# Two of the four down chunks of a narrow item in full precision from the staged weights

## The chip, the cores and the metric

The kernel runs on one core of one Trainium2 chip. The metric is the device time of one execution in microseconds (us); lower is better. Engines are named as in the profile: PE is TensorE (PEld its weight loads), DVE is VectorE, ACT is ScalarE, POOL is GpSimd, SP is the queue that issues most DMAs.

## The reference

One decoder layer over 1024 tokens of width 1024: a recurrent branch and an attention branch, then a mixture of 32 experts, of which each token takes 4. The change lies in the experts:

```python
def expert_block(args):
    x_blk, e = args
    gu = x_blk @ w_gate_up[e] + b_gate_up[e]
    g = jnp.minimum(gu[:, :D_EXPERT], SWIGLU_LIMIT)
    u = jnp.clip(gu[:, D_EXPERT:], -SWIGLU_LIMIT, SWIGLU_LIMIT)
    act = (u + 1.0) * (g * jax.nn.sigmoid(SWIGLU_ALPHA * g))
    return act @ w_down[e] + b_down[e]
```

Everything is float32. Both products of an expert are 1024 wide in the contraction; gate and up have 2048 outputs, down has 1024.

## The kernel before

Stages A to D (projections, recurrence, attention, routing) end at about 597 us of the profiled span; stage E, the experts, is the rest. The routing sorts the 4096 token and expert pairs into **items**: one expert and up to 256 of its tokens, the tokens being the moving columns of the matmuls. An item runs in the code of its width class (`WIDTHS`: 256, 192, 184, 176 and so on down to 72), and the classes are run in the order `ORDER`, so that wide and narrow items alternate in small runs. Here there are 32 items: 16 wider than 128 columns, and 16 of at most 128 columns, called **slim** below. In order of time their widths are 184, 128 three times, 176, 120 three times, 168 three times, 112 four times, 160 four times, 104, 152 twice, 96, 144 three times, 88, 136 twice, 72 three times.

An item's weights are 12 **chunks** of 256 columns: chunks 0 to 7 alternate between gate and up, 8 to 11 are down. They arrive in six staging slots `w_st` of 2 MB (two chunks each; slots 4 and 5 hold down), issued by SP. To multiply in float16 without losing precision, each chunk is split in two: ACT writes `w_hi` = float16(weights) (`split_hi`, L1848), DVE writes `w_lo` = weights - `w_hi` (`split_lo`, L1963) and takes a maximum of part of it (`E_peak`). PE then makes three float16 matmuls for each of the 16 pairs of contraction block and output half: hi by hi, lo by hi, hi by lo (`split_chunk`, L2157 to L2160), 48 for a chunk. The split chunks stand in a ring of six (`RING`), four (`RI`) ahead of PE. The activation is split in the same way: DVE forms `product` (L2030), ACT `a_hi` (L1903), DVE `a_lo` (L2037).

The order on each engine is written out by hand. In the loop over `c` (0 to 7), DVE clips a gate or an up result, and splits chunk `c + 4`; after an odd `c` it does product and `a_lo` of pair `c // 2`. Then come `fold` (sums of the accumulated checks), the split of the next item's input (`x_part`, L1982) and its chunks 0 to 3. ACT follows in step: `silu`, `split_hi`, `a_hi`; then `x_part` 0 and 1, chunk 0 of the next item, `x_part` 2 and 3, and `y_bias` (L1895, which empties a down bank into `y_t`) alternating with chunks 1 to 3. After the last `y_bias` and `y_part` of an item stand a load of the Silu table (`warm`, L1912) and the split of chunk 4. PE runs the eight gate and up chunks, transposes half of the next item's rows, then waits for `a_s` (three of four `a_lo` done) and runs the first 6 of 8 contraction blocks of down chunks 0 and 1, the rest of chunk 0, eight transposes, the rest of chunk 1, then chunks 2 and 3. Chunk 2 waits until `y_bias(0)` has emptied its bank; transposes of `y_t` follow chunks 2 and 3. A following item's gate chunk 0 comes directly behind.

SP issues, for the item i in work, slots 2, 3, 4, 5 of item i+1 and then slots 0 and 1 of item i+2, each as soon as DVE has split both chunks of that slot. POOL gathers the rows of item i+2 and adds the results of item i-1 into the output by indirect DMAs. A third way to multiply, `whole_chunk`, is used only in the stage G that redoes the experts when a check fails (it does not here): one float32 matmul from `w_st` for each pair, 16 for a chunk.

## Time and profile before

| | |
|---|---|
| time, median of 3 runs | 1947.15 us (1944.9 to 1947.18) |
| time of the profiled execution | 1945.93 us, span 1944.2 us |
| mean granted TensorE clock over the span | 0.966 of full |
| busy share of the span | PE 90%, PEld 82%, DVE 80%, ACT 70%, POOL 22% |
| DMA, mean over the span | 247 GB/s |

Times in the trace are counted from the start of the span. A busy PE is no measure of its load, since each of its pipelined matmuls is recorded with its latency; the distance from one start to the next is what counts. Items are delimited by the start of their first gate matmul.

### The profile page before, as it was taken

Reading aid. Unit: us, or ns where it says so; the run is one execution under the profiler, and the core shown is the slowest. Engines: PE = TensorE matmul, PEld = TensorE weight load, DVE = VectorE, ACT = ScalarE, POOL = GpSimd, SP = SyncE. Lnnn points to the kernel's source line nnn. Section 1 sums busy time; section 2 is a strip of 40 time slices with the busy share of each in tenths; the row PEclk is TensorE's granted clock in tenths of the full one; section 3 lists DMA queues with packets and bytes.
Section 4 is the critical chain, followed back from the end, with each engine's and each line's share of the span. In section 5 each row is a group of like instructions: output and inputs, shape, how many; then the busy total and the mean of one; then the engine's idle time right before and its main releaser. Section 6 shows DMA issues by size and latency. Waiting matters only on the chain.

```text
span 1944.2 us, 56138 instructions
## 1 busy us (share of the span) xinstructions
PE 1755.9 (90%) x22750; PEld 1594.8 (82%) x22750; DVE 1562.9 (80%) x2906; ACT 1360.3 (70%) x1773; POOL 420.2 (22%) x303
## 2 busy tenths in 40 slices
PE   8999998979977989998999987999989889989773
PEld 6777756658857989988999887999989889989663
DVE  5543747764377899899988999988899999999997
ACT  6674428862116788787777888777787788878885
POOL 4010000001002232132212233222133233232323
PEclk9999989989978999999999999999999999999997
DMA  4211010014459899899998899998899999999991
GB/s 148 54 44 44 22 55 12 1 37 151 163 179 329 292 362 325 301 335 351 340 309 300 306 352 349 353 321 301 299 355 323 337 362 311 346 342 340 341 327 47
DMA packets 251437, 479.49 MB, mean 247 GB/s; under 512 B 17312, under 2 KB 38096, under 8 KB 251264
## 3 DMA queue, kind: packets, MB, share of 16 engines
q1 hardware_dynamic: 231040, 443.59, 63.2%
q0 software_dynamic: 20256, 33.94, 8.0%
q8 instruction: 98, 1.61, 0.4%
q14 instruction: 43, 0.35, 0.1%
HBM read 466.96 MB, written 47.19 MB: 264 GB/s over the span
## 4 chain that ended last, share of the span: by engine, by line
PE 27%; DVE 16%; issue 15%; ACT 10%; ACTq 1%; DVEq 0%; POOLq 0%; POOL 0%
DVE E_w_lo L1963 9%; ACT E_w_hi L1848 5%; PE E_p_d L2157 3%; PE E_p_d L2160 3%; PE E_p_d L2159 3%; PE E_p_g L2157 3%; PE E_p_g L2159 3%; PE E_p_g L2160 3%; PE E_p_u L2157 3%; PE E_p_u L2160 3%; PE E_p_u L2159 3%; ACT E_y_t L1895 3%; PE E_p_t L2115 2%; DVE E_up L2020 2%; DVE E_gate L2013 2%
## 5 line engine op out<-in xcount | busy, mean ns | idle before, releaser
L1963 DVE SCALAR_TENSOR_TENSOR E_w_lo<-E_w_st,E_w_hi 128x2048 f16<-128x2048 f32 x388 | 885.8, 2283 | 25.4 <-ACT E_w_hi L1848 25.4
L1848 ACT ACTIVATE E_w_hi<-E_w_st 128x2048 f16<-128x2048 f32 x388 | 740.5, 1909 | 25.7 <-PEq L1328 25.7
L2157 PE MATMUL E_p_d<-E_a_hi,E_w_hi 128*128 128x112 f16 (+13 forms) x2048 | 377.5, 227 | 90.6 <-DVE E_a_lo L2037 72.2
L2159 PE MATMUL E_p_d<-E_a_lo,E_w_hi 128*128 128x112 f16 (+13 forms) x2048 | 377.3, 227 | 0.0
L2160 PE MATMUL E_p_d<-E_a_hi,E_w_lo 128*128 128x112 f16 (+13 forms) x2048 | 377.2, 227 | 0.0
L2157 PE MATMUL E_p_g<-E_x_hi,E_w_hi 128*128 128x112 f16 (+13 forms) x2048 | 360.0, 222 | 15.5 <-issue 8.0
L2157 PE MATMUL E_p_u<-E_x_hi,E_w_hi 128*128 128x112 f16 (+13 forms) x2048 | 358.5, 221 | 7.8 <-DVE E_w_lo L1963 7.8
L2160 PE MATMUL E_p_g<-E_x_hi,E_w_lo 128*128 128x112 f16 (+13 forms) x2048 | 359.9, 222 | 1.5 <-issue 1.5
L2159 PE MATMUL E_p_g<-E_x_lo,E_w_hi 128*128 128x112 f16 (+13 forms) x2048 | 359.8, 222 | 1.5 <-issue 1.5
L2159 PE MATMUL E_p_u<-E_x_lo,E_w_hi 128*128 128x112 f16 (+13 forms) x2048 | 358.4, 221 | 0.1
L2160 PE MATMUL E_p_u<-E_x_hi,E_w_lo 128*128 128x112 f16 (+13 forms) x2048 | 358.4, 221 | 0.0
L2157 PEld LDWEIGHTS E_p_d<-E_a_hi,E_w_hi 128*128 128x128 f16 x2048 | 208.0, 102 | 102.8 <-DVE E_w_lo L1963 42.7
L1783 POOL DMA_INDIRECT out<-E_y_rows,E_idx_out x66 | 146.8, 2225 | 380.0 <-ACT E_y_rows L1865 363.3
L2157 PEld LDWEIGHTS E_p_g<-E_x_hi,E_w_hi 128*128 128x128 f16 x2048 | 200.9, 98 | 19.3 <-issue 10.5
L2159 PEld LDWEIGHTS E_p_d<-E_a_lo,E_w_hi 128*128 128x128 f16 x2048 | 208.1, 102 | 1.2
L2157 PEld LDWEIGHTS E_p_u<-E_x_hi,E_w_hi 128*128 128x128 f16 x2048 | 200.3, 98 | 10.5 <-DVE E_w_lo L1963 10.4
L2160 PEld LDWEIGHTS E_p_d<-E_a_hi,E_w_lo 128*128 128x128 f16 x2048 | 208.3, 102 | 0.0
L2160 PEld LDWEIGHTS E_p_g<-E_x_hi,E_w_lo 128*128 128x128 f16 x2048 | 201.1, 98 | 1.8 <-issue 1.7
L2159 PEld LDWEIGHTS E_p_g<-E_x_lo,E_w_hi 128*128 128x128 f16 x2048 | 201.1, 98 | 0.6
L2159 PEld LDWEIGHTS E_p_u<-E_x_lo,E_w_hi 128*128 128x128 f16 x2048 | 200.5, 98 | 0.6 <-issue 0.2
L2160 PEld LDWEIGHTS E_p_u<-E_x_hi,E_w_lo 128*128 128x128 f16 x2048 | 200.5, 98 | 0.0
L1903 ACT ACTIVATE E_a_hi<-E_up 128x320 f16<-128x320 f32 (+13 forms) x128 | 54.1, 423 | 135.3 <-DVE E_up L2030 135.3
(405 smaller groups left out, 3243.1 us busy)
## 6 DMA issues: line engine op xcount, KB each, us to landing
E_w_st<-in_w_gate_up SPq DMA_DIRECT2D x130, 2048.0 KB, 9.8
E_w_st<-in_w_down SPq DMA_DIRECT2D x64, 2048.0 KB, 10.4
A_w_st<-in_w_in SPq DMA_DIRECT2D x20, 512.0 KB, 3.9
A_x_rows<-in_x SPq DMA_DIRECT2D x8, 512.0 KB, 7.4
C_x_res<-in_x SPq DMA_DIRECT2D x8, 512.0 KB, 4.3
x_rows<-C_x SPq DMA_DIRECT2D x8, 512.0 KB, 5.1
out<-C_x SPq DMA_DIRECT2D x8, 512.0 KB, 5.8
h_rows<-C_h SPq DMA_DIRECT2D x8, 512.0 KB, 4.2
```

Source lines behind the costliest of these rows:

```text
L1783: pool.indirect_dma_start(a.out[0], bass.IndirectOffsetOnAxis(ap=idx_out[:, b:b + 1], axis=0), y_rows[:, b, :], None, bounds_check=token_m ...
L1848: act.activation(w_hi[r][:], staged(c), ACT.Copy, scale=SW).then_inc(hi_s if c < NG else down_hi_s, 1)
L1895: ins = act.activation(y_t[:, 2 * j + h, 0:w], p_d[j % 2][:, h, 0:w], ACT.Identity, bias=bias[:, 16 + 2 * j + h:17 + 2 * j + h], scale=1.0 ...
L1903: act.activation(a_hi[:, 2 * j:2 * j + 2, 0:w], up[j % 2][:, :, 0:w], ACT.Copy, scale=SA / S2).then_inc(act_hi_s, 1)
L1963: dve.scalar_tensor_tensor(out=w_lo[r][:], in0=staged(c), scalar=SW, in1=w_hi[r][:], op0=ALU.mult, op1=ALU.subtract, accum_out=total[:, c: ...
L2013: ins = dve.tensor_scalar(gate[j % 2][:, h, 0:w], p_g[j % 2][:, h, 0:w], bias[:, 2 * j + h:2 * j + h + 1], S1 * LIMIT, ALU.add, ALU.min)
L2020: ins = dve.tensor_scalar(up[j % 2][:, h, 0:w], p_u[j % 2][:, h, 0:w], bias[:, 8 + 2 * j + h:9 + 2 * j + h], S1 * (LIMIT + 1.0), ALU.add, ...
L2115: ins = pe.transpose(bank[:, q // 2, (q % 2) * P:(q % 2 + 1) * P], rows[:, g // 2, k * P:(k + 1) * P], m.ident[:])
L2157: pe.matmul(o_, wh, hi[:, k, 0:w], start=h == 0 and k == 0, stop=False, skip_group_check=True)
L2159: pe.matmul(o_, wh, lo[:, k, 0:w], start=False, stop=False, skip_group_check=True)
L2160: ins = pe.matmul(o_, wl, hi[:, k, 0:w], start=False, stop=k == KT - 1, skip_group_check=True)
```

## The change

In a slim item, down chunks 10 and 11 (the last two of four) are no longer split. PE multiplies them with `whole_chunk`, in float32 directly from staging slot 5, 16 instructions for a chunk instead of 48. For that the product is kept in float32 in a new buffer `a_slim`, beside its two halves, in the place of the wide `a_hi` and `a_lo`; `y_bias` takes another scale for these chunks. ACT and DVE leave out the two splits; ACT then counts up the semaphores of the missing splits after the last down chunk, and DVE those of the missing maxima. Since slot 5 is now free only when PE has finished the item, SP issues its load after those of slots 0 and 1 of item i+2, for items of every width.

```diff
--- before.py
+++ after.py
@@ -1595,6 +1595,9 @@
         a_f = at("a_f", [P, KT, CHUNK], F32, o * KIB)
         if fast:
             a_hi, a_lo = (at(n, [P, KT, CHUNK], F16, (o + 4 * i) * KIB) for i, n in enumerate(("a_hi", "a_lo")))
+            a_slim = at("a_slim", [P, KT, P], F32, o * KIB)
+            a_slim_hi, a_slim_lo = (at(n, [P, KT, P], F16, (o + 4 + 2 * i) * KIB)
+                                    for i, n in enumerate(("a_slim_hi", "a_slim_lo")))
         rows = at("rows", [P, NB, D], F32, 144 * KIB)
         y_t = at("y_t", [P, KT, CHUNK], F32, 152 * KIB)
         y_rows = at("y_rows", [P, NB, D], F32, 160 * KIB)
@@ -1641,6 +1644,12 @@
         def ring(c):
             return c % RING
 
+        def n_split(w):
+            return (NP if w > P else NP // 2) if fast else 0
+
+        def parts_of(w):
+            return (a_hi, a_lo) if w > P else (a_slim_hi, a_slim_lo)
+
         EARLY = 2
 
         def border(eng, v):
@@ -1729,18 +1738,17 @@
                     sp.wait_ge(lo_s, NG * i + NG + 4)
                     load(e_later, 1)
 
-                def load_down(i, e_next):
-                    sp.wait_ge(down_lo_s, NP * i + 2)
-                    load(e_next, 4)
-                    sp.wait_ge(down_lo_s, NP * i + 4)
-                    load(e_next, 5)
+                def load_down(i, e_next, half):
+                    sp.wait_ge(down_lo_s, NP * i + 2 * half + 2)
+                    load(e_next, 4 + half)
 
                 if fast:
                     with sp.Fori(0, n_items - 1) as i:
                         e_next = expert(sp, i + 1)
                         load_up(i, e_next)
-                        load_down(i, e_next)
+                        load_down(i, e_next, 0)
                         load_later(i)
+                        load_down(i, e_next, 1)
                 else:
                     with sp.Fori(0, n_items - 1) as i:
                         e_next = expert(sp, i + 1)
@@ -1891,16 +1899,20 @@
                         if j == 0:
                             act.wait_ge(bias_s, i + 1)
                         act.wait_ge(d_mm, NP * i + j + 1)
+                        if fast and j == NP - 1 and n_split(w) < NP:
+                            act.sem_inc(down_hi_s, NP - n_split(w))
+                            act.sem_inc(down_lo_s, NP - n_split(w))
                         for h in range(2):
                             ins = act.activation(y_t[:, 2 * j + h, 0:w], p_d[j % 2][:, h, 0:w], ACT.Identity,
                                                  bias=bias[:, 16 + 2 * j + h:17 + 2 * j + h],
-                                                 scale=1.0 / SW / SA if fast else 1.0 / S2)
+                                                 scale=1.0 / SW / SA if j < n_split(w) else 1.0 / S2)
                         ins.then_inc(yt_s, 1)
 
                     def activated_hi(j):
 
                         act.wait_ge(act_s, NP * i + j + 1)
-                        act.activation(a_hi[:, 2 * j:2 * j + 2, 0:w], up[j % 2][:, :, 0:w], ACT.Copy, scale=SA / S2
+                        src = up[j % 2][:, :, 0:w] if w > P else a_slim[:, 2 * j:2 * j + 2, 0:w]
+                        act.activation(parts_of(w)[0][:, 2 * j:2 * j + 2, 0:w], src, ACT.Copy, scale=SA / S2
                                        ).then_inc(act_hi_s, 1)
 
                     def next_hi(c):
@@ -1916,8 +1928,9 @@
                         if fast:
                             if c >= RING - RI:
                                 act.wait_ge(gu_mm, NG * i + c - (RING - RI) + 1)
-                            act.wait_ge(w_in[slot(c + RI)], 16 * (i + 1))
-                            split_hi(c + RI, ring(c + RI))
+                            if c + RI < NG + n_split(w):
+                                act.wait_ge(w_in[slot(c + RI)], 16 * (i + 1))
+                                split_hi(c + RI, ring(c + RI))
                             if c % 2 == 1:
                                 activated_hi(c // 2)
                         else:
@@ -2027,15 +2040,18 @@
                         dve.wait_ge(up_s, FREE + NP * i + j + 1)
                         if j == 0:
                             dve.wait_ge(d_mm, NP * i)
-                        dve.scalar_tensor_tensor(out=up[j % 2][:, :, 0:w] if fast else a_f[:, 2 * j:2 * j + 2, 0:w],
+                        to = a_slim if fast else a_f
+                        dve.scalar_tensor_tensor(out=up[j % 2][:, :, 0:w] if fast and w > P else to[:, 2 * j:2 * j + 2, 0:w],
                                                  in0=up[j % 2][:, :, 0:w],
                                                  scalar=S1 * (1.0 - LIMIT), in1=gate[j % 2][:, :, 0:w],
                                                  op0=ALU.max, op1=ALU.mult).then_inc(act_s if fast else a_s, 1)
 
                     def activated_lo(j):
                         dve.wait_ge(act_hi_s, NP * i + j + 1)
-                        dve.scalar_tensor_tensor(out=a_lo[:, 2 * j:2 * j + 2, 0:w], in0=up[j % 2][:, :, 0:w],
-                                                 scalar=SA / S2, in1=a_hi[:, 2 * j:2 * j + 2, 0:w],
+                        src = up[j % 2][:, :, 0:w] if w > P else a_slim[:, 2 * j:2 * j + 2, 0:w]
+                        hi, lo = parts_of(w)
+                        dve.scalar_tensor_tensor(out=lo[:, 2 * j:2 * j + 2, 0:w], in0=src,
+                                                 scalar=SA / S2, in1=hi[:, 2 * j:2 * j + 2, 0:w],
                                                  op0=ALU.mult, op1=ALU.subtract).then_inc(a_s, 1)
 
                     for c in range(NG):
@@ -2047,7 +2063,10 @@
                             product(j)
                         if fast:
                             cc = c + RI
-                            split_lo(NG * i + cc + 1 if cc < NG else NP * i + cc - NG + 1, cc, ring(cc))
+                            if cc < NG + n_split(w):
+                                split_lo(NG * i + cc + 1 if cc < NG else NP * i + cc - NG + 1, cc, ring(cc))
+                            else:
+                                dve.sem_inc(down_peak_s, 1)
                             if c % 2 == 1:
                                 activated_lo(j)
                     if fast:
@@ -2188,13 +2207,13 @@
                         turn_rows(i + 1, g, lambda: pe.wait_ge(y_rows_s, FREE + NP * i + 1 + g))
 
                     def down(j, k0=0, k1=KT):
-                        if fast:
-                            split_chunk(NG + j, p_d[j % 2], a_hi, a_lo, k0, k1)
+                        if j < n_split(w):
+                            split_chunk(NG + j, p_d[j % 2], *parts_of(w), k0, k1)
                         else:
-                            whole_chunk(NG + j, p_d[j % 2], a_f, k0, k1)
+                            whole_chunk(NG + j, p_d[j % 2], a_slim if fast else a_f, k0, k1)
 
                     def down_lo_sy(j):
-                        if fast:
+                        if j < n_split(w):
                             pe.wait_ge(down_lo_s, NP * i + j + 1)
                         else:
                             pe.wait_ge(w_in[slot(NG + j)], 16 * (i + 1))
```

On DVE, in the class of 112 columns, from `c` = 5 to the fold (chunk 9 comes from slot `E_w_st_5394`, chunks 10 and 11 from `E_w_st_5395`; line numbers are those of the file that the row is from). Before:

```order
L1963 SCALAR_TENSOR_TENSOR E_w_lo_5863,E_total<-E_w_st_5394,E_w_hi_5857 128x2048
L1957 TENSOR_REDUCE E_peak<-E_w_hi_5857 128x1
L2037 SCALAR_TENSOR_TENSOR E_a_lo<-E_up_5876,E_a_hi 128x2x112
L2013 TENSOR_SCALAR E_gate_5875<-E_p_g,E_bias 128x112 x2
L1963 SCALAR_TENSOR_TENSOR E_w_lo_5864,E_total<-E_w_st_5395,E_w_hi_5858 128x2048
L1957 TENSOR_REDUCE E_peak<-E_w_hi_5858 128x1
L2020 TENSOR_SCALAR E_up_5877<-E_p_u,E_bias 128x112 x2
L2027 REGISTER_ALU
L2030 SCALAR_TENSOR_TENSOR E_up_5877<-E_up_5877,E_gate_5875 128x2x112
L1963 SCALAR_TENSOR_TENSOR E_w_lo_5865,E_total<-E_w_st_5395,E_w_hi_5859 128x2048
L1957 TENSOR_REDUCE E_peak<-E_w_hi_5859 128x1
L2037 SCALAR_TENSOR_TENSOR E_a_lo<-E_up_5877,E_a_hi 128x2x112
```

Now, at the same place:

```order
L1976 SCALAR_TENSOR_TENSOR E_w_lo_5863,E_total<-E_w_st_5394,E_w_hi_5857 128x2048
L1970 TENSOR_REDUCE E_peak<-E_w_hi_5857 128x1
L2053 SCALAR_TENSOR_TENSOR E_a_slim_lo<-E_a_slim,E_a_slim_hi 128x2x112
L2026 TENSOR_SCALAR E_gate_5878<-E_p_g,E_bias 128x112 x2
L2033 TENSOR_SCALAR E_up_5880<-E_p_u,E_bias 128x112 x2
L2040 REGISTER_ALU
L2044 SCALAR_TENSOR_TENSOR E_a_slim<-E_up_5880,E_gate_5878 128x2x112
L2053 SCALAR_TENSOR_TENSOR E_a_slim_lo<-E_a_slim,E_a_slim_hi 128x2x112
```

Two splits of 2048 columns and two maxima are gone from DVE between the last clips; nothing else moved there.

On PE, the end of a slim item of 112 columns. Before, chunks 2 and 3 are 48 rows each; the last of chunk 2 and the first of chunk 3:

```order
L2157 MATMUL E_p_d<-E_a_hi,E_w_hi_5858 128x112
L2159 MATMUL E_p_d<-E_a_lo,E_w_hi_5858 128x112
L2160 MATMUL E_p_d<-E_a_hi,E_w_lo_5864 128x112
L2124 REGISTER_ALU
L2130 MATMUL E_p_t<-ident,E_y_t 128x128 x2
L2157 MATMUL E_p_d<-E_a_hi,E_w_hi_5859 128x112
L2159 MATMUL E_p_d<-E_a_lo,E_w_hi_5859 128x112
```

Now all of chunks 2 and 3:

```order
L2219 REGISTER_ALU
L2188 MATMUL E_p_d<-E_a_slim,E_w_st_5395 128x112 x16
L2143 REGISTER_ALU
L2149 MATMUL E_p_t<-ident,E_y_t 128x128 x2
L2188 MATMUL E_p_d<-E_a_slim,E_w_st_5395 128x112 x16
L2143 REGISTER_ALU
L2149 MATMUL E_p_t<-ident,E_y_t 128x128 x2
```

32 float32 matmuls stand where 96 float16 ones stood; their stationary operand is read from slot 5 itself.

On SP, the end of the loop over items (`E_w_st_5390` and `5391` are slots 0 and 1, `5394` and `5395` slots 4 and 5). Before:

```order
L1697 DMA E_w_st_5394<-in_w_down 128x8x512
L1735 REGISTER_ALU
L1697 ISA
L1697 DMA E_w_st_5395<-in_w_down 128x8x512
...
L1697 DMA E_w_st_5390<-in_w_gate_up 128x8x512
L1729 REGISTER_ALU
L1697 ISA
L1697 DMA E_w_st_5391<-in_w_gate_up 128x8x512
```

Now:

```order
L1706 DMA E_w_st_5394<-in_w_down 128x8x512
...
L1706 DMA E_w_st_5390<-in_w_gate_up 128x8x512
L1738 REGISTER_ALU
L1706 ISA
L1706 DMA E_w_st_5391<-in_w_gate_up 128x8x512
L1742 REGISTER_ALU
L1706 ISA
L1706 DMA E_w_st_5395<-in_w_down 128x8x512
```

The load of slot 5 moved behind those of slots 0 and 1.

## Rows read from the trace of the kernel before

**Rows 1.** The page's costliest groups: count, busy us and mean ns.

```profile
L1963 DVE SCALAR_TENSOR_TENSOR E_w_lo<-E_w_st,E_w_hi 128x2048 f16<-128x2048 f32 x388 | 885.8, 2283 | 25.4 <-ACT E_w_hi L1848 25.4
L1848 ACT ACTIVATE E_w_hi<-E_w_st 128x2048 f16<-128x2048 f32 x388 | 740.5, 1909 | 25.7 <-PEq L1328 25.7
```

**Rows 2.** Windows of slim items (stretch, us, busy by engine, PEclk, DMA share, GB/s).

```profile
651.30:770.90 119.60, 109.95 (x1814) 106.96 (x1813) 112.42 (x206) 98.24 (x121) 37.70 (x21) 0.99 0.99 345
818.80:937.10 118.30, 105.69 (x1814) 103.01 (x1812) 111.31 (x205) 97.25 (x121) 37.05 (x21) 0.97 1.00 348
1075.00:1230.50 155.50, 134.40 (x2418) 130.50 (x2416) 147.84 (x274) 128.91 (x161) 48.98 (x28) 0.97 1.00 350
1406.80:1444.70 37.90, 32.42 (x607) 31.13 (x605) 35.85 (x67) 31.38 (x41) 11.41 (x7) 0.95 1.02 353
1529.10:1566.50 37.40, 29.05 (x606) 27.66 (x606) 35.51 (x68) 31.00 (x41) 11.14 (x7) 1.00 1.03 354
1690.30:1728.30 38.00, 30.11 (x605) 28.64 (x604) 35.54 (x68) 31.28 (x42) 11.22 (x7) 0.91 1.02 353
1810.10:1884.90 74.80, 52.69 (x1210) 49.77 (x1210) 69.82 (x136) 61.58 (x80) 22.11 (x13) 0.91 0.99 350
```

**Rows 3.** Windows, two single items: of 112 columns and of 160.

```profile
1191.10:1230.50 39.40, 34.10 (x606) 32.95 (x603) 37.67 (x70) 32.75 (x41) 12.80 (x8) 0.96 0.99 349
1230.50:1274.60 44.10, 43.50 (x608) 43.27 (x609) 40.24 (x73) 34.80 (x43) 11.59 (x8) 1.00 0.91 316
```

**Rows 4.** Timeline of DVE in the item from 1191.1: start, us.

```profile
1196.68 2.29 DVE L1963 SCALAR_TENSOR_TENSOR E_w_lo<-E_w_st,E_w_hi 128x2048 f16<-128x2048 f32 x1 [0.85 <-ACT E_w_hi L1848]
...
1215.01 0.57 DVE L2013 TENSOR_SCALAR E_gate<-E_p_g,E_bias 128x112 f32<-128x112 f32 x2
1215.50 2.28 DVE L1963 SCALAR_TENSOR_TENSOR E_w_lo<-E_w_st,E_w_hi 128x2048 f16<-128x2048 f32 x1
```

**Rows 5.** Timeline of PE, first down matmul (128, 112, 112, 72 columns).

```profile
674.81 0.22 PE L2157 MATMUL E_p_d<-E_a_hi,E_w_hi 128*128 128x128 f16 x1
...
1098.09 0.21 PE L2157 MATMUL E_p_d<-E_a_hi,E_w_hi 128*128 128x112 f16 x1 [2.19 <-DVE E_a_lo L2037]
...
1215.24 0.21 PE L2157 MATMUL E_p_d<-E_a_hi,E_w_hi 128*128 128x112 f16 x1 [3.31 <-DVE E_a_lo L2037]
1215.29 0.21 PE L2159 MATMUL E_p_d<-E_a_lo,E_w_hi 128*128 128x112 f16 x1
...
1832.77 0.19 PE L2157 MATMUL E_p_d<-E_a_hi,E_w_hi 128*128 128x72 f16 x1 [3.67 <-DVE E_a_lo L2037]
```

**Rows 6.** Timeline of ACT at the end of the item from 1191.1.

```profile
1219.11 1.07 ACT L1854 ACTIVATE E_x_hi<-E_p_t 128x512 f16<-128x512 f32 x2
...
1224.19 0.59 ACT L1895 ACTIVATE E_y_t<-E_p_d,E_bias 128x112 f32<-128x112 f32 x2
...
1231.37 0.64 ACT L1895 ACTIVATE E_y_t<-E_p_d,E_bias 128x112 f32<-128x112 f32 x2
...
1233.80 1.89 ACT L1848 ACTIVATE E_w_hi<-E_w_st 128x2048 f16<-128x2048 f32 x1
```

**Rows 7.** Timeline of PE in stages B and C, float32 matmuls.

```profile
338.94 1.75 PE L863 MATMUL B_p_o<-B_probs_t,v 128*64 128x128 f32 x28
...
487.32 1.87 PE L1284 MATMUL C_p_l<-C_w_router,C_h2t 128*128 128x32 f32 x16
489.02 0.48 PE L1252 MATMUL C_p_o<-wo_hi,C_mix_hi 128*128 128x512 f32 x1
```

**Rows 8.** Windows of 3.4 us with a halved clock.

```profile
1215.50:1218.90 3.40, 3.40 (x41) 3.40 (x39) 3.37 (x8) 2.28 (x3) 0.00 (x0) 0.50 1.05 387
1840.20:1843.60 3.40, 2.92 (x36) 2.71 (x36) 3.40 (x5) 2.84 (x5) 1.19 (x2) 0.50 1.05 385
```

**Rows 9.** One load issued at 1729.49 (us to landing), and the split of chunk 10 on ACT.

```profile
E_w_st<-in_w_gate_up SPq DMA_DIRECT2D x1, 2048.0 KB, 8.0
...
1750.36 1.90 ACT L1848 ACTIVATE E_w_hi<-E_w_st 128x2048 f16<-128x2048 f32 x1
```

## The prediction

> **What bounds the kernel now.** I read the page's costliest groups first, then windows cut at the items, then the timelines of single engines. The 388 splits on DVE and the 388 on ACT are the largest groups of their engines, at 2283 and 1909 ns each [rows 1]. The windows have, after the stretch, its length, then the busy time of PE, PEld, DVE, ACT and POOL (with counts), the granted clock, the DMA share and GB/s; they run from the first gate matmul of an item to that of the next. In a wide item PE is busy for 43.50 of 44.10 us and DVE for 40.24 [rows 3]: PE sets the pace. In the slim item before it DVE is busy for 37.67 of 39.40, PE for 34.10 [rows 3]. The seven stretches of rows 2 hold 15 of the 16 slim items, by class 128, 120, 112 (3, 3, 4 items), 104, 96, 88 and 72 (1, 1, 1, 2): the length hardly follows the width (39.9 us for 128 columns, 37.4 for 72), since DVE's twelve splits are as long in each [rows 2]. The 16th has the end of the program behind it. PE stands still for 3.31 us before its first down matmul, for DVE's a_lo [rows 5]. So slim items are bound by DVE, wide ones by PE, and a gain can come from slim items only.
>
> **What goes.** Per slim item DVE loses two splits, which lie back to back with its other work: 2 x 2.28 = 4.56 us [rows 1, 4]; their small maxima overlap with the splits. ACT loses 2 x 1.91 = 3.8 us [rows 1]. If DVE alone set the pace, 16 x 4.56 = 73 us would be saved. It does not, as the following shows.
>
> **What comes: the float32 matmul.** No float32 matmul of 128 by 128 with 72 to 128 moving columns is in the trace. The nearest: the router's, 8 instructions of 32 moving columns, stand as 16 records from 487.32 to 489.02, so 1.70 / 8 = 0.213 us each [rows 7]. Stage B's, with 64 stationary and 128 moving columns, run in pairs side by side: 28 records in 1.75 us less the last one's 0.27, so 14 pairs of records at 0.107, or 0.214 for one instruction of two records, while a load of 2 x 64 columns goes on beside it [rows 7]. One with few moving columns and one with 128 cost the same, so I take 0.22 for all slim widths, with bounds 0.213 and, if the weight load did not overlap at all, 0.4 (two records, each 0.107 for the load and 0.107 x 112/128 = 0.093 for the moving columns). A chunk is 16 x 0.22 = 3.5 us. The float16 chunk is 48 x 0.049 = 2.35 us at 112 columns [rows 5] and, in proportion to the columns, 2.7 at 128 and 1.6 at 72. PE therefore gains 1.6 to 3.8 us of work per item, just where DVE loses some.
>
> The Trainium skill (FP8 and Floating Point Precision, TensorE Precision Notes) says true FP32 takes four passes through the array; for 112 columns alone that would be 4 x 47 = 0.19 us, an estimate, which the router's row contradicts as a floor: at 32 columns it costs 0.213, so something other than the moving columns sets it there. By 0.19 the two chunks would be 0.9 us shorter per item.
>
> **The new chain of a slim item.** I put time 0 at PE's first down matmul, which waits for DVE's third a_lo; up to there the two orders are alike. Then, at 112 columns:
> - DVE clips and multiplies pair 3 without a split between (gate 0.5, up 0.6, product 0.4; the gate's row and the 2.28 behind it that falls out are in rows 4): product done at about +1.3, where it was at +3.6.
> - ACT: a_hi, two x_hi (1.07) to +2.8, chunk 0 of the next item (1.91) to +4.7, the other two x_hi, for which PE has transposed by +5.0 (84 matmuls x 0.049 and 8 transposes x 0.11), to +5.9, first y_t (0.6) to +6.6 [rows 1, 6].
> - PE waits for this y_t, then chunk 2, two transposes, chunk 3, two transposes: 2 x (3.5 + 0.25) = 7.6. The item ends at +14.5 with small gaps (+14.8 at 128 columns, where the transposes come later).
> - Behind it ACT, from the last y_t through the table load to the end of the split of chunk 4, needs 1233.80 + 1.89 - 1231.37 = 4.3 us [rows 6]. DVE starts its split of that chunk there, and from 1196.68 to 1215.24 it runs 18.5 us without a pause to the point 0 of the next item [rows 4, 5].
>
> So the round closes over ACT, DVE and PE at 14.5 + 4.3 + 18.5 = 37.3 us. I take the distance from an item's start to point 0 from the items behind a wide one, where DVE starts without a delay: 674.81 - 651.3 = 23.5 at 128 columns, 1098.09 - 1075.0 = 23.1 at 112, 1832.77 - 1810.1 = 22.7 at 72, and the others in between [rows 2, 5]. Against rows 2: three of 128, 3 x (23.5 + 14.8) = 114.9 for 119.6; three of 120, 3 x 37.8 for 118.3; four of 112, 4 x 37.6 for 155.5; 37.5 for 37.9; 37.4 for 37.4; 37.3 for 38.0; two of 72, 2 x 37.2 for 74.8; and the last, by its shorter front, about 1. Gains of 4.7, 4.9, 5.1, 0.4, 0, 0.7, 0.4 and 1: 17 us.
>
> **What this loses.** (a) Semaphore counts now stand as instructions of ACT and DVE; no row shows their price. Between 0 and 0.2 us an item, I take 0.1: 1.6 us. (b) The clock. Behind PE's pause of 3.31 us the granted clock falls to half (1.2 of 2.4 GHz) for 3.4 us [rows 5, 8]; the class means below 1.00 show it in six of the seven stretches [rows 2]. Before, PE had slack for it; now PE is on the path. At half clock 3.4 us of matmuls lose 1.7, of which 0.5 is covered by the wait for y_t at 112 columns: 1.2 x about 3 of 4 items = 3.6. At 72 and 88 columns a second such stretch comes 7 us behind the first [rows 8], now in the float32 chunks: 3 x 1.1 = 3.3, part of it lying on pauses. (c) The load of slot 5. A load lands 8.0 us after issue on an idle queue [rows 9], the next ones 2.10 MB / 387 GB/s = 5.4 apart [rows 8]. Issued third, from 1729.5 on, slot 5 would land at 1729.5 + 8.0 + 2 x 5.4 = 1748.3, and with the rows' scatter between (1 to 3 us) at 1749 to 1751; ACT splits chunk 10 at 1750.36 [rows 9]. In wide items of 136 to 152 columns it is about just in time; I take 1 us in all, bounds 0 and 10. In slim items chunk 10 is first read by PE some 30 us into the item: hidden. A DMA queue that gets 6 x 5.4 = 32.3 us of loads and 3 to 4 of rows in 37.4 us stays short of full.
>
> Sum: 17 - 1.6 - 3.6 - 3.3 - 1 = 7.5, rounded 8 us. On the profiled execution's 1945.93 us that is 1938; the median of the runs is 1.2 higher, so 1939.
>
> **Rivals.**
> - *DVE's relief counts in full* (0.08): if the wait for y_t and PE's chunks hid elsewhere, 73 us less, 1874; with half of it, 1910. Against it: PE has only 5 us of slack in 39.4 [rows 3], and at 112 columns the float32 chunks take 2.3 us of it.
> - *Nothing is won* (0.19): PE's longer chunks give back what DVE saves, 1944 to 1950. For it: at 72 to 104 columns my sum is already near zero, and (b) and (c) need only be twice as large.
> - *The halved clock decides* (0.16): the pauses before down and before chunk 2 halve the clock in each of the 13 items of 120 columns and less, and in their float32 chunks too: 13 x (1.2 + 1.7) = 38 us against 17 - 1.6 won, so 22 us slower, 1969. It decides from 1.2 us an item. The float32 chunks pay it in full, since nothing covers them.
> - *Weight load in series* (0.04): at 0.4 a chunk takes 6.4 us, 5.8 more an item, 93 us in all, so 2032. The Trainium skill (TensorE: Matmul & The Clock Gate, Part 3, The mechanism) has such a rule: weight loads overlap matmuls in flight only when the row group differs. Rows 5 speak against it: at 0.049 a matmul of 112 columns leaves no time for a load in series.
>
> **How the numbers follow.** The forecast case, a gain of 4 to 25 us, has 0.53, with its own range 1924 to 1943. Below 1924 lies 0.08, above 1952 about 0.13. So the range is 1923 to 1954. About 0.2% (3.9 us) is what a measurement of this kernel can tell from no change. Faster: 0.53 + 0.08 = 0.61; same 0.19; slower 0.16 + 0.04 = 0.20.
>
> **What would show it.** DVE in slim items busy for about 33 us, no longer the bound; float32 records at 0.11 apart; chunk 2 waiting for y_t, the last y_t starting at once behind the last down matmul; slim items of about 37.5 us at all widths; wide items unchanged. The prediction is wrong if float32 records are 0.2 apart, if the clock halves in chunks 2 and 3 of most slim items, or if ACT waits for slot 5 in wide ones.

## The result, and the profile after

The changed kernel takes 1919.3 us (median of 4 runs, 1917.01 to 1922.69), the kernel before 1946.03 (4 runs, 1941.15 to 1947.18): a ratio of 0.9869, 95% interval 0.9846 to 0.9892, so 21 to 30 us faster. The prediction said 1939 (1923 to 1954): right in direction, too small by about 20 us, and just below its range. The profiled execution took 1922.69 us (span 1920.9), 23.2 less than the one before. In what follows, sums are made on the two profiles; the profiled execution of the changed kernel is the slowest of its four, so they account for 23.2 us of the 26.7 between the medians.

The page's groups of the splits, and the new group of float32 matmuls (from the groups by line), answer to [rows 1]:

```profile
L1976 DVE SCALAR_TENSOR_TENSOR E_w_lo<-E_w_st,E_w_hi 128x2048 f16<-128x2048 f32 x356 | 813.0, 2284 | 29.0 <-ACT E_w_hi L1856 28.9
L1856 ACT ACTIVATE E_w_hi<-E_w_st 128x2048 f16<-128x2048 f32 x356 | 679.8, 1910 | 25.6 <-PEq L1328 24.8
```

32 splits are gone from each engine, and the mean of the others is the same. The windows have, after the stretch, its length, then the busy time of PE, PEld, DVE, ACT and POOL, the granted clock, the DMA share and GB/s. The windows of the slim classes, cut as in [rows 2], and two single items, of 112 and of 160 columns, as in [rows 3]:

```profile
652.80:767.30 114.50, 112.29 (x1718) 111.11 (x1717) 100.28 (x190) 87.65 (x115) 37.93 (x21) 1.00 1.02 360
815.20:928.20 113.00, 107.49 (x1719) 106.31 (x1718) 99.95 (x190) 87.09 (x115) 37.72 (x21) 1.00 1.03 365
1066.00:1216.20 150.20, 138.44 (x2291) 136.90 (x2290) 132.20 (x253) 115.49 (x153) 47.72 (x28) 0.99 1.02 363
1392.50:1430.80 38.30, 34.37 (x573) 33.85 (x573) 33.30 (x64) 28.93 (x39) 10.17 (x7) 0.96 1.02 361
1515.20:1553.20 38.00, 33.01 (x574) 32.35 (x574) 33.37 (x65) 28.70 (x39) 10.13 (x7) 0.96 1.02 361
1675.90:1713.50 37.60, 31.39 (x573) 30.72 (x573) 33.22 (x65) 28.81 (x40) 12.34 (x7) 0.95 1.01 360
1795.20:1867.40 72.20, 55.73 (x1145) 53.74 (x1145) 64.40 (x128) 56.57 (x78) 25.18 (x14) 0.98 1.02 363
1179.10:1216.20 37.10, 34.18 (x575) 33.80 (x573) 32.90 (x64) 28.81 (x38) 12.50 (x7) 1.00 1.03 364
1216.20:1260.30 44.10, 43.53 (x611) 43.29 (x609) 38.72 (x70) 33.93 (x42) 8.81 (x7) 1.00 0.90 317
```

The slim stretches are shorter by 5.1, 5.3, 5.3, -0.4, -0.6, 0.4 and 2.6 us, 17.7 together. The single slim item has 4.2 us of DVE idle (37.10 less 32.90). The single wide item takes what it took. The 16 wide items together take 706.6 us for 706.3, by the starts of their items; four of them moved and cancel: the first, of 184 columns, from 54.2 to 55.7, one of 144 from 41.8 to 40.7, and the two of 136 from 40.9 and 40.8 to 40.1 and 41.7. The last item, with the program's end behind it, runs from 1867.4 to 1920.9: 53.5 us where it was 59.3 (1884.9 to 1944.2). 17.7 and 5.8 are 23.5: all of the difference, within 0.3.

PE in the down phase of two items, of 112 columns (first, from 1164.93) and of 72, answers to [rows 5]: what a row waited for stands in brackets.

```profile
1164.93 0.21 PE L2176 MATMUL E_p_d<-E_a_slim_hi,E_w_hi 128*128 128x112 f16 x1 [2.18 <-DVE E_a_slim_lo L2053]
...
1171.42 3.80 PE L2188 MATMUL E_p_d<-E_a_slim,E_w_st 128*128 128x112 f32 x32 [0.73 <-ACT E_y_t L1906]
1175.05 0.38 PE L2149 MATMUL E_p_t<-ident,E_y_t 128*128 128x128 f32 x2
1175.27 3.72 PE L2188 MATMUL E_p_d<-E_a_slim,E_w_st 128*128 128x112 f32 x32
...
1179.05 0.21 PE L2176 MATMUL E_p_g<-E_x_hi,E_w_hi 128*128 128x112 f16 x1
...
1202.07 0.21 PE L2176 MATMUL E_p_d<-E_a_slim_hi,E_w_hi 128*128 128x112 f16 x1 [2.19 <-DVE E_a_slim_lo L2053]
...
1817.80 0.19 PE L2176 MATMUL E_p_d<-E_a_slim_hi,E_w_hi 128*128 128x72 f16 x1 [3.68 <-DVE E_a_slim_lo L2053]
...
1823.59 3.76 PE L2188 MATMUL E_p_d<-E_a_slim,E_w_st 128*128 128x72 f32 x32 [1.21 <-ACT E_y_t L1906]
1827.18 0.38 PE L2149 MATMUL E_p_t<-ident,E_y_t 128*128 128x128 f32 x2
...
1831.15 0.20 PE L2176 MATMUL E_p_g<-E_x_hi,E_w_hi 128*128 128x72 f16 x1
...
1853.28 0.19 PE L2176 MATMUL E_p_d<-E_a_slim_hi,E_w_hi 128*128 128x72 f16 x1 [3.68 <-DVE E_a_slim_lo L2053]
```

A float32 chunk is 32 records; from its first to the transposes behind it 3.63 us pass at 112 columns (1175.05 - 1171.42) and 3.59 at 72 (1827.18 - 1823.59), so 0.113 us a record, and 0.226 a matmul, at both widths. The round that the prediction closed over three engines (from PE's first down matmul in one item to that in the next) stands here as it was written: from the first down matmul to the item's end 1179.05 - 1164.93 = 14.1 us; from there to the end of ACT's split of chunk 4 the row below gives 1181.57 + 1.89 - 1179.05 = 4.4; DVE, which starts its split of chunk 4 there, needs 1202.07 - 1183.46 = 18.6 to the next first down matmul. Sum 37.1. At 72 columns the same three are 13.4, 4.4 (1833.61 + 1.89 - 1831.15) and 17.8: 35.5.

ACT at the end of the items, answering to [rows 6]:

```profile
1179.19 0.60 ACT L1906 ACTIVATE E_y_t<-E_p_d,E_bias 128x112 f32<-128x112 f32 x2 [1.17 <-PE E_p_d L2188]
...
1181.57 1.89 ACT L1856 ACTIVATE E_w_hi<-E_w_st 128x2048 f16<-128x2048 f32 x1
...
1833.61 1.89 ACT L1856 ACTIVATE E_w_hi<-E_w_st 128x2048 f16<-128x2048 f32 x1
```

The last y_t follows directly on PE's last down matmul, as forecast.

### The profile page after: what moved, and what is told of

Its sections match the earlier page's. It is cut to its first block, busy times and chain, and to the rows that moved or that the text cites. A ratio compares the mean times of both kernels' runs of the same rounds, so it can differ in the third digit from the quotient of the medians.

```text
span 1920.9 us, 55050 instructions
## 1 busy us (share of the span) xinstructions
PE 1778.9 (93%) x22238; PEld 1626.4 (85%) x22238; DVE 1493.5 (78%) x2810; ACT 1303.0 (68%) x1741; POOL 413.4 (22%) x303
## 4 chain that ended last, share of the span: by engine, by line
PE 40%; issue 11%; DVE 10%; ACT 7%; ACTq 0%; DVEq 0%; POOLq 0%; POOL 0%
PE E_p_d L2188 6%; DVE E_w_lo L1976 5%; PE E_p_d L2176 4%; PE E_p_d L2179 4%; PE E_p_d L2178 4%; PE E_p_g L2176 3%; PE E_p_g L2178 3%; PE E_p_g L2179 3%; PE E_p_u L2176 3%; PE E_p_u L2179 3%; PE E_p_u L2178 3%; ACT E_w_hi L1856 3%; PE E_p_t L2134 2%; ACT E_y_t L1906 2%; DVE E_up L2033 1%
## 5 line engine op out<-in xcount | busy, mean ns | idle before, releaser
L1976 DVE SCALAR_TENSOR_TENSOR E_w_lo<-E_w_st,E_w_hi 128x2048 f16<-128x2048 f32 x356 | 813.0, 2284 | 29.0 <-ACT E_w_hi L1856 28.9
L1856 ACT ACTIVATE E_w_hi<-E_w_st 128x2048 f16<-128x2048 f32 x356 | 679.8, 1910 | 25.6 <-PEq L1328 24.8
L2176 PE MATMUL E_p_d<-E_a_hi,E_w_hi 128*128 128x160 f16 (+6 forms) x1024 | 211.2, 232 | 11.5 <-ACT E_y_t L1906 8.4
L2178 PE MATMUL E_p_d<-E_a_lo,E_w_hi 128*128 128x160 f16 (+6 forms) x1024 | 211.2, 232 | 0.0
L2179 PE MATMUL E_p_d<-E_a_hi,E_w_lo 128*128 128x160 f16 (+6 forms) x1024 | 211.1, 232 | 0.0
L1773 POOL COPY E_idx_in<-rows_in 128x2 uint32 (+1 forms) x33 | 28.5, 864 | 499.8 <-PE E_p_t L2134 499.5
L2188 PE MATMUL E_p_d<-E_a_slim,E_w_st 128*128 128x112 f32 (+6 forms) x1024 | 120.2, 276 | 12.7 <-ACT E_y_t L1906 12.7
L2188 PEld LDWEIGHTS E_p_d<-E_a_slim,E_w_st 128*128 128x128 f32 x1024 | 116.8, 192 | 14.7 <-issue 14.7
L1895 ACT ACTIVATE E_gate<-E_gate 128x320 f32<-128x320 f32 (+13 forms) x128 | 54.0, 422 | 94.8 <-DVE E_gate L2026 94.2
```

Of the source, the lines that this page charges most:

```text
L1773: pool.tensor_copy(idx_in[:], m.rows_in[:, bass.ds(i * NB, NB)]).then_inc(idx_s, 1)
L1856: act.activation(w_hi[r][:], staged(c), ACT.Copy, scale=SW).then_inc(hi_s if c < NG else down_hi_s, 1)
L1895: act.activation(gate[j % 2][:, :, 0:w], gate[j % 2][:, :, 0:w], ACT.Silu, scale=ALPHA / S1).then_inc(silu_s, 1)
L1976: dve.scalar_tensor_tensor(out=w_lo[r][:], in0=staged(c), scalar=SW, in1=w_hi[r][:], op0=ALU.mult, op1=ALU.subtract, accum_out=total[:, c: ...
L2176: pe.matmul(o_, wh, hi[:, k, 0:w], start=h == 0 and k == 0, stop=False, skip_group_check=True)
L2178: pe.matmul(o_, wh, lo[:, k, 0:w], start=False, stop=False, skip_group_check=True)
```

## The experiments

Each ran beside the kernel before on the same chip; the medians of before were 1943.45 us (e1 to e4), 1944.43 (e5 to e8) and 1945.05 (e9 to e12).

**e1: float32 on PE, the splits kept.** In the changed kernel the conditions that leave out the splits are set to true, ACT's counting up of the missing semaphores to false, and slot 5's load also waits for PE's last down matmul (cuts in the diffs are marked by three dots).

```diff
-                        if fast and j == NP - 1 and n_split(w) < NP:
+                        if False:
...
-                            if c + RI < NG + n_split(w):
+                            if True:
...
-                            if cc < NG + n_split(w):
+                            if True:
...
+                        sp.wait_ge(d_mm, NP * i + 4)
                         load_down(i, e_next, 1)
```

> The changed kernel, but ACT and DVE still split chunks 10 and 11 of slim items (nobody reads them), and the load of slot 5 also waits for the item's last down matmul. It prices the float32 chunks alone. Theory A (the round over ACT, DVE and PE of the prediction): before, ACT turned to the last y_t 1.4 us after PE was done, so of the 2.3 us that float32 adds at 112 columns (1.6 at 128, 3.8 at 72) about 1 us an item shows, 10 to 25 us in all: 1956 to 1971. Theory B (PE's added work is paid in full wherever it lies): 16 x 2.6 = 42 us, about 1988. Theory C (float32 chunks are free): 1946.

Measured: 1981.66 us (ratio 1.022, 1.0182 to 1.0259). While DVE keeps its splits, the float32 matmuls cost 38 us, near theory B's 42 and above all of theory A. The 38 hold two other things that this run doesn't part: the load order, and the clock, which stood halved (at 1.2 of 2.4 GHz) for 67.6 us of the 15 slim items before the last one, for 44.4 in the kernel before (by the granted clock of their windows).

**e2: the relief alone.** PE runs the 48 float16 matmuls of chunks 10 and 11 in slim items on what the ring happens to hold.

```diff
-                        if j < n_split(w):
+                        if fast:
                             split_chunk(NG + j, p_d[j % 2], *parts_of(w), k0, k1)
                         else:
-                            whole_chunk(NG + j, p_d[j % 2], a_slim if fast else a_f, k0, k1)
+                            whole_chunk(NG + j, p_d[j % 2], a_f, k0, k1)
```

> The changed kernel, but down chunks 2 and 3 of slim items are multiplied as 48 float16 matmuls each, on whatever split chunks 4 and 5 left in the ring, so two chunks of the output of slim items are wrong. It prices what DVE and ACT lose without the float32 chunks. Theory A: the round closes over PE, so it shortens by 2 x (3.5 - 2.35) = 2.3 us at 112 columns (1.6 at 128, up to 3.8 at 72), 37 us below the changed kernel, 1883, unless loads stop it: six loads and the rows take some 36 us of DMA an item, which would leave 1895 to 1905. Theory B (ACT and DVE alone set the slim items since the change): no change against 1919.

Measured: 1902.85 us (0.9797, 0.9781 to 0.9813), as theory A has it where loads stop it. By the two ratios, the float32 matmuls cost 14 us on top of the relief (0.9869 - 0.9797). Three wide items behind a slim one grow (43.7 us for 42.2 at 152 columns); in these three, ACT waits 5.1 us for slot 5. Slim items of 96 to 104 columns come down to 34.0 and 34.4 at a DMA share of 1.03 and 1.04, so the loads don't set the 37.1 us of the changed kernel.

**e3: the load order alone,** on the kernel before.

```diff
-                        load_down(i, e_next)
+                        load_down(i, e_next, 0)
                         load_later(i)
+                        load_down(i, e_next, 1)
```

> The kernel before with only the load of slot 5 moved behind those of slots 0 and 1 of the item after. Theory A (slot 5 lands just in time): 1946, within 4 us. Theory B (ACT waits for slot 5 in wide items of 136 to 152 columns, or a gain from other loads landing earlier): over 4 us away, ACT's split of chunk 10 then idle before it for a DMA.

Measured: 1957.44 us (1.0078, 1.0061 to 1.0095), 14 us slower, so theory B by its size, but not at its place: the slim items grow, while of the wide ones only the first (by 0.8 us) and one of 136 columns (by 1.1) do. Its waits on ACT have a row that neither the kernel before nor the changed one has (line, releaser: us in total, times, longest):

```profile
ACT E_w_hi L1847 <- DMA E_w_st<-in_w_down: 19.7, 21, 2.1
```

ACT's split of chunk 10 waits for slot 5, 17.4 of the 19.7 us in slim items. The changed kernel doesn't pay this, for its slim items split nothing from slot 5.

**e4: matmuls in PE's pause.** In the changed kernel, eight matmuls of 512 columns ahead of the first down chunk.

```diff
+                    if fast and w <= 120:
+                        for _ in range(8):
+                            pe.matmul(p_d[0][:].rearrange("p a n -> p (a n)"), m.ident_b[:],
+                                      m.ident_b[:].unsqueeze(1).to_broadcast([P, 4, P]), start=True, stop=True)
                     pe.wait_ge(a_s, NP * i + 3)
```

> The changed kernel with 8 bfloat16 matmuls of 512 columns (0.216 us each at full clock, 1.7 us in all) in PE's pause before the first down matmul of items of up to 120 columns. In the changed kernel's trace the clock fell in 5 of the 13 such items (11, 19, 22, 26, 30). Theory A (the halved clock costs 1.2 us where it falls, so 5 to 6 us in all): the granted clock stays full there, 1913 to 1915. Theory B (the fall is covered by the wait for y_t, so the clock costs nothing): 1919 with a full clock. Theory C (the filler is too short to hold the clock): falls as before, 1919.

Measured: 1916.62 us (0.9865, 0.9833 to 0.9897), no gain over the changed kernel that its interval can tell, so the time decides between none of the theories; the windows do. Windows of the first item of 112 columns, of the one of 104, of the second of 72, and of a stretch in the latter:

```profile
1065.30:1102.50 37.20, 36.01 (x583) 34.62 (x582) 33.30 (x64) 29.03 (x39) 12.51 (x7) 1.00 1.04 365
1390.00:1426.60 36.60, 34.35 (x582) 32.97 (x582) 33.19 (x64) 28.85 (x39) 12.63 (x7) 1.00 1.04 365
1824.30:1864.70 40.40, 33.95 (x583) 31.63 (x581) 33.02 (x65) 28.16 (x39) 12.91 (x7) 0.87 1.03 368
1855.40:1864.50 9.10, 9.10 (x45) 9.10 (x45) 5.81 (x8) 3.49 (x5) 3.47 (x2) 0.50 0.96 340
```

The first two had a fall of the clock in the changed kernel and took 38.8 (1066.0 to 1104.8) and 38.3 us: a fall costs 1.6 and 1.7. The filler is too long for 120 columns, where PE's pause is 1.1 us (38.1 us for 37.6). In the third the clock fell all the same, from 1854.4 on: behind a wait of 1.2 us for y_t ahead of the first float32 chunk, through the rest of that chunk and all of the second. It takes 40.4 us there, for 36.3 in the changed kernel, which is most of what the filler saved elsewhere.

**e5 to e7: the relief taken back, engine by engine.** The changed kernel, in which DVE (e5), ACT (e6) or both (e7) run an operation as long as a split in the place of each of the two that were left out, on buffers that nobody else uses then.

```diff
+        junk = at("junk", [P, 1], F32, 202 * KIB + 768)
...
                             else:
+                                dve.scalar_tensor_tensor(out=w_lo[ring(cc)][:], in0=y_t[:], scalar=SW,
+                                                         in1=w_hi[ring(cc - 2)][:], op0=ALU.mult, op1=ALU.subtract,
+                                                         accum_out=junk[:, 0:1])
                                 dve.sem_inc(down_peak_s, 1)
...
+                            else:
+                                act.activation(w_hi[ring(c + RI)][:], y_t[:], ACT.Copy, scale=SW)
```

> The changed kernel, in which DVE alone gets its two operations of 2048 columns back in each slim item, at the places of the splits of chunks 10 and 11; they read and write buffers that nothing else uses at that time, so that neither a load nor ACT is waited for, and the output stays right. Theory A: the round of a slim item closes over DVE, so 4.56 us of DVE time come back on the path and slim items take what they take where only the float32 matmuls were added (40 to 42 us), less the waits for slot 5 there: 1960 to 1975 us; the last item's end, which hangs on DVE alone, grows by 4.5 to 5 us (53.5 to 58). Theory B: it was ACT's relief that paid, and DVE has slack by now: 1920 to 1930 us. Theory C, the size that the prediction gave to the relief (a gain of 17 us before charges): 1936 us.

> The changed kernel, in which ACT alone gets its two operations of 2048 columns back, with no load waited for. Theory A: ACT is on the path between PE's first down matmul and chunk 2, which waits for the first y_t; with the two splits ACT's first x_hi stood 2 us later in the kernel before, so y_t comes up to 2 us later: 1935 to 1955 us, with the wait for y_t at 2 to 3 us in place of 0.9. Theory B: ACT has 7 to 8 us of idle time in a slim item, which takes the 3.8 us: 1917 to 1924 us. The last item's end stays at 53.5 us by both.

> The changed kernel with both DVE's and ACT's two operations of 2048 columns back: what is left against the kernel before is the float32 matmuls and the order of the loads, without the wait for slot 5. Theory A (the waits for slot 5 are what the load order costs, 11.7 us of them in the run with the float32 matmuls alone): 1965 to 1975 us, against 1981.66 there. Theory B (the reliefs add up, each on a path of its own): above 1985 us. Theory C (the late load costs by its transfers and not by the wait): 1980 us as there.

Measured: e5 1979.73 us (1.0169, 1.0149 to 1.0188), e6 1925.89 (0.9903, 0.9886 to 0.9919), e7 1989.2 (1.0235, 1.0218 to 1.0252). By the ratios, DVE's two operations are worth 58 us beside the float32 matmuls (1.0169 - 0.9869), ACT's 7. So e5 is theory A's in kind, 5 us above its range, and e6 lies 2 us above theory B's. Part of the 58 is the clock. In the 15 slim items ahead of the last one it stood halved for 74.5 us in e5 and for 17.1 in the changed kernel, and half of the difference, 29 us, is the most that this can have cost PE. Where the clock held, an item of 112 columns is 3.1 us longer in e5; the one of 88 and the second of 72, where stretches of 17 and 20 us at the halved clock begin, are 9.3 and 9.9 longer. An item of 112 columns in e5, e6 and e7, one row of each, where the changed kernel has 37.1:

```profile
1126.20:1166.40 40.20, 34.77 (x574) 33.90 (x573) 37.20 (x68) 28.90 (x38) 12.45 (x7) 1.00 0.94 335
```

```profile
1139.00:1176.80 37.80, 34.52 (x574) 33.81 (x572) 32.77 (x64) 32.18 (x40) 13.05 (x7) 1.00 1.01 362
```

```profile
1122.40:1162.60 40.20, 34.78 (x575) 33.90 (x573) 37.35 (x68) 32.51 (x40) 12.46 (x7) 1.00 0.95 335
```

e5 has the length of e7 here, without any of ACT's load: the round closes over DVE. (That execution of e7 was its fastest, 1980.11 us; the others took 1988 to 1993, and no profile shows where. By its median e7 is 71 us above the changed kernel, for 65 of e5 and e6 together, which is what theory B of e7 says; only the profiled execution speaks against it.) The waits for y_t, which theory A of e6 spoke of, grew from 12.7 to 14.4 us in all, not by 2 us each. In e7 the waits for slot 5 are down to one of 0.4 us, and it is no faster than e1, so e1's 11.7 us of such waits cost nothing: theory A of e7 fell there. The last item with the program's end is 56.7 us long in e5, 55.2 in e6, 53.5 in the changed kernel: DVE's splits make it 3.2 longer, though the clock stood halved there for longer too, and ACT's 1.7, where both theories of e6 had nothing.

**e8, e9: the first y_t earlier,** in the changed kernel and in the one before.

```diff
+                    if fast:
+                        y_bias(0)
                     for g in range(2, 2 * NB):
                         x_part(i + 1, g)
-                    y_bias(0)
+                    if not fast:
+                        y_bias(0)
```

> The changed kernel with the first y_bias ahead of x_part 2 and 3 on ACT, in items of all widths. Theory A: PE's wait for y_t ahead of chunk 2 (0.9 to 1.4 us in slim items, 0.7 in wide ones) is on the path and vanishes: 16 x 0.9 + 14 x 0.7 = 24 us, so 1893 to 1900 us. Theory B: in slim items it only moves, since DVE's x_lo and the next item's splits come later by as much: wide items alone gain, 1908 to 1912 us. Theory C: ACT now waits for chunk 0 of down before it takes x_part 2, and is late for all that follows: 1920 to 1935 us.

> The kernel before, with the first y_bias ahead of x_part 2 and 3 on ACT in all items. Theory A: its slim items are bound by DVE, so PE's wait for y_t there costs nothing, and only the 15 wide items gain 0.7 us each: 1932 to 1936 us with slim items as long as before. Theory B: slim items gain the same 0.8 us as in the changed kernel, since the wait lies on a round that PE, ACT and DVE close together: 1918 to 1924 us. Theory C: ACT's x_hi come later and DVE with them, slim items longer: above 1940 us.

Measured: e8 1902.55 us (0.9782, 0.9765 to 0.9798), e9 1927.77 (0.9906, 0.9889 to 0.9924): 17 us each against the kernel that it is made from, and each between the ranges of its theories A and B. Wide items lose 0.7 us in both (45.3 for 46.0 at 168 columns). Of e8, two items of 112 columns and one of 160, and the first rows of PE's waits. Of y_t one wait of 0.2 us is left; the changed kernel has the two rows shown last:

```profile
1131.50:1169.40 37.90, 35.71 (x575) 35.45 (x573) 33.08 (x64) 28.80 (x38) 9.82 (x7) 0.95 1.01 361
1169.40:1205.60 36.20, 34.02 (x575) 33.76 (x573) 32.77 (x64) 28.70 (x38) 12.36 (x7) 1.00 1.02 366
1248.90:1292.30 43.40, 43.40 (x611) 43.32 (x610) 39.31 (x70) 34.05 (x43) 8.44 (x7) 1.00 0.91 320
```

```profile
PE E_p_d L2179 <- DVE E_a_slim_lo L2056: 32.7, 13, 3.7
PE E_p_u L2179 <- DVE E_w_lo L1979: 5.9, 6, 1.3
```

```profile
PE E_p_d L2188 <- ACT E_y_t L1906: 12.7, 16, 1.2
PE E_p_d L2176 <- ACT E_y_t L1906: 8.4, 15, 0.6
```

A slim item gains 0.9 (36.2 for 37.1) where the clock holds, so the wait was on the round. But the clock now falls in three of the four items of 112 columns, where it fell in one, and takes the gain back. In e9 the slim items together gain 6 us, half of what theory B gives, by the starts of their items, while the clock stood halved for longer in them (58.0 us for 44.4).

**e10: the filler in the kernel before,** in items of up to 112 columns.

```diff
+                    if fast and w <= 112:
+                        for _ in range(8):
+                            pe.matmul(...)
                     pe.wait_ge(a_s, NP * i + 3)
```

> The kernel before, with eight matmuls of 512 columns in PE's pause ahead of down, in items of up to 112 columns, so that the clock does not fall there. Theory A (the prediction's: before, PE has slack for a halved clock): no change, 1941 to 1947 us. Theory B: the round of a slim item runs through PE's down phase before the change too, so each of its 11 or so falls cost 0.7 to 1.5 us, and part of the change's gain is that it has fewer of them: 1928 to 1937 us.

Measured: 1947.72 us (12 runs; 1.0011, 1.0 to 1.0023): no gain, as the prediction had it. It is not a clean test: the fall at the first down matmul is gone, but later pauses then halve the clock. The first and the second item of 112 columns:

```profile
1073.90:1111.90 38.00, 34.09 (x615) 32.20 (x614) 35.54 (x67) 31.35 (x41) 11.29 (x7) 1.00 1.02 349
1111.90:1151.60 39.70, 35.28 (x614) 33.41 (x612) 37.26 (x70) 32.33 (x41) 12.38 (x8) 0.96 0.99 353
```

The first takes the 38.0 us that it took with a fall: there the halved clock was indeed covered. The kernel before shows the same by itself. Its second item of 112 columns had a fall, its third had none, and they take 39.06 and 39.05 us by their starts:

```profile
1113.00:1152.00 39.00, 33.85 (x606) 32.93 (x604) 37.26 (x70) 32.35 (x41) 12.39 (x8) 0.96 1.01 357
1152.00:1191.10 39.10, 32.41 (x607) 31.48 (x605) 37.37 (x70) 32.45 (x41) 12.49 (x8) 1.00 0.98 347
```

It doesn't hold for every fall: the second item of 128 columns takes 39.7 us without one before, and 40.4 with a late one here, in an item that e10 doesn't change.

**e11: one chunk in float32.**

```diff
-            return (NP if w > P else NP // 2) if fast else 0
+            return (NP if w > P else NP - 1) if fast else 0
```

> The changed kernel with chunk 11 alone in float32; chunk 10 is split by ACT and DVE as before, from slot 5. Theory A: the late load of slot 5 costs only where a slim item splits from it, so here half of the gain without the load order (about 19 us) meets the 14 us of the load order alone: 1935 to 1942 us, and ACT waits for slot 5. Theory B: the gain is proportional to the chunks and the load hidden: 1930 to 1933 us. Theory C: the gain comes with the first split taken from DVE, since PE is the bound from there on: 1918 to 1925 us.

Measured: 1936.63 us (0.9956, 0.994 to 0.9972), a third of the gain, as theory A has it, and the wait for slot 5 is back:

```profile
ACT E_w_hi L1856 <- DMA E_w_st<-in_w_down: 21.9, 20, 2.8
```

**e12: earlier y_t, and the filler at up to 112 columns:** the edits of e8 and e10 in the changed kernel.

> The changed kernel with the first y_bias ahead of x_part 2 and 3, and the eight matmuls in PE's pause in items of up to 112 columns alone. Theory A: each of the ten or so falls of the clock that the profile with the early y_bias shows costs 1.4 to 1.7 us on the path, and the filler fits into the pause: 1887 to 1893 us. Theory B: a filler costs what it saves (5 us in the earlier run, within its interval): 1897 to 1903 us.

Measured: 1888.74 us (1886.86 to 1893.0; 0.9706, 0.9692 to 0.9721), theory A: by the ratios some 32 us below the changed kernel and 15 below e8. Its four items of 112 columns, and the two of 72:

```profile
1055.30:1200.00 144.70, 143.14 (x2322) 138.11 (x2321) 131.37 (x253) 114.93 (x153) 49.74 (x28) 1.00 1.04 371
...
1768.30:1838.10 69.80, 58.26 (x1162) 53.59 (x1162) 63.42 (x129) 56.69 (x78) 25.89 (x15) 1.00 1.02 365
```

The clock is whole in all 15 slim items, which take 543.7 us together, for 553.7 in e8 and 563.8 in the changed kernel. What is next shows too: ACT waits 8.4 us, in 6 places, for slot 5 in wide items.

## Why the prediction was right in direction and too small

The mechanism was right: slim items were bound by DVE, the new round goes over all three engines, PE's float32 chunks cost 3.6 us (forecast 3.5), wide items stay in sum. The step that failed is the gain of 17 us, the first term of the sum 17 - 1.6 - 3.6 - 3.3 - 1 = 7.5: it measured 30.7 (17.3 + 7.6 + 5.8, below) before the 7.2 us that the clock takes, where the profiles give 23.2 in all. Term by term:

- **The last item, "by its shorter front, about 1": 5.8.** The largest error in a single item. I counted its front alone. The front, up to the first down matmul, is 2.2 us shorter (22.1 for 24.3, and 22.0 in e5, so it isn't DVE's relief that shortens it). Behind it the chain that ended last runs over DVE: its splits of a next item's chunks that is never run, then the final sums. There DVE's relief shows nearly in full: from the first down matmul to PE's last ones 16.4 us pass, for 20.5 before and 20.4 in e5; what follows is 0.7 shorter in e5 than in the changed kernel, so that e5 is 3.2 longer in all.
- **The rounds of 104 to 72 columns, 37.5 to 37.2: 36.6 to 35.2.** The largest error in sum. I took 14.5, 4.3 and 18.5 us from an item of 112 columns for all widths, and changed only the front. At 72 the first and the last are 13.4 and 17.8, since PE's chunks 0 and 1, DVE's clips and products and ACT's y_t all shrink with the columns. Without the falls of the clock (36.6, 36.5 and 36.3 from e4's items, 35.9 from the changed kernel's own, and 35.2 as an estimate for the last from 36.3 less the 1.1 that its slower matmuls cost) these five items gain 7.6 us; I had 1.5: 6.1 more. At 96 columns, where neither the item before nor that of e4 had a fall, 0.9 us are gained (37.4 to 36.5) and I had none. At the other widths the items before had falls, and what these cost there no run shows.
- **The rounds of 128 to 112: 38.3, 37.8, 37.6; measured 38.1, 37.6, 37.1.** These ten items gain 15.7 us, 17.3 without their one fall of the clock; I had 14.7: 2.6 more.
- **(a) semaphore counts, 1.6:** nothing is left in the sum for them. No run priced them alone.
- **(b) the clock, 6.9:** about right in size, wrong in form. I had 1.2 us in three of four items and a second fall at 72 and 88. In this execution it fell in five slim items, at 112 (once), 104, 96, 88 and 72 (once), and never a second time: 1.6 us and, in the other four, 1.7, 1.5, 1.3 and 1.1, so 7.2. That 6.9 meets 7.2 is luck. At 112 columns I had 0.5 of a fall's 1.7 us covered by the wait for y_t, and next to nothing was.
- **(c) the load of slot 5, 1:** 0 here. Its place was wrong: I looked for it in wide items, where e3 shows 2.3 us of waits; it is slim items that can't afford it, and these no longer split from slot 5. e11, which does, pays again.

The differences are 4.8 + 6.1 + 2.6 + 1.6 - 0.3 + 1 = 15.8, and 7.5 + 15.8 = 23.3, for 23.5 measured.

Of the rivals, *the relief counts in full* fell with e2: even with PE's work unchanged 41 us are won, not 73. *Nothing is won* took my gain near zero at the narrow widths, and fell with it. *The halved clock decides* fell: where it falls it costs 1.1 to 1.7 us, but it fell in 5 of the 13 items, once in each. PE's pause shrank too (3.31 to 2.19 us at 112 columns), but that it is why the clock held is not shown: behind the same 2.2 us it fell in three of four such items in e8, and before it held once behind 3.31. *Weight load in series* fell: 0.226 us a matmul, near the lower bound. That bound was itself read low: in the trace the router's records start 0.112 us apart, so 0.223 a matmul at 32 columns. The Trainium skill (FP8 and Floating Point Precision, TensorE Precision Notes) gives four passes for true FP32; here 32, 72 and 112 columns cost nearly the same, so something other than the passes sets the price at these widths.

One rival the prediction set aside by taking PE to have slack for the clock before, and it is settled at 112 columns alone: that part of the gain is the clock falling less often. It stood halved for 44.4 us of the 15 slim items before the last one, and for 17.1 now. Half of the difference, 13.7 us, bounds it from above; at 112 columns a fall at the first down matmul cost the kernel before nothing, and at the other widths what they cost it stays open.

What a term is worth depends on the others. The relief saves 41 us with float16 matmuls (e2), and DVE's part alone 58 with float32 ones (e5); the float32 matmuls cost 14 us beside the relief, 38 without it (e1), though the clock has a part in the 58 and the 38. Neither is a property of the edit: it is how far the round is from its next limit.

## What to carry to other kernels

Where three engines close a round, write the round down with its three durations and work it out for each width: here its form was right to 0.5 us, and what was carried over unscaled from one width made 6.1 of the 15.8 us of error. Look at the program's end apart, with the chain that ended last: an engine that is relieved everywhere else may be the only one there. And when an edit makes a late wait vanish, look at the next one behind it: e8 and e12, 32 us, came from a wait of 0.9 us ahead of PE's new chunks and from the pause in front of them.

## What was not expected of the hardware

The halved clock mostly lasts 3.4 us, as in [rows 8]. But in e5, in the item of 88 columns and behind a first stretch of 3.4 us, it stayed halved for 17 us, and the item took 46.9 us; e7 shows the same at the same place. In e1, e5 and e7 another such stretch, of 20 us, begins in the second item of 72 columns, and these items took 46.0 to 46.2 us.

```profile
1711.50:1758.40 46.90, 39.66 (x573) 38.35 (x573) 38.81 (x70) 29.08 (x41) 12.29 (x7) 0.79 0.98 341
1741.90:1758.90 17.00, 16.65 (x89) 16.35 (x88) 10.23 (x13) 8.91 (x15) 6.19 (x4) 0.50 0.90 311
```

PE was busy for all but 0.35 us of it, behind a pause of 1.3 us, and most of it was the two float32 chunks, at 6.9 and 6.8 us each for 3.6 at the full clock. What sets its length stays open.
